# Picking expert numbers: VectorE compares and sums 25 columns, GpSimd multiplies and folds 50 to 25

### What does this kernel compute?

```python
sv, si = lax.top_k(sc, PEER_TOPK)                     # 8 heads, 2 halves, best 16 of 128 keys
cand = sv[:, :, 0, :, None] + sv[:, :, 1, None, :]    # sums of pairs
cidx = si[:, :, 0, :, None] * N_KEYS + si[:, :, 1, None, :]
fv, fi = lax.top_k(cand, PEER_TOPK)                   # best 16 pairs: value and place
eidx = jnp.take_along_axis(cidx, fi, axis=-1)         # expert numbers at these places
gate = jax.nn.softmax(fv, axis=-1)
```

### What does the change do?

The compare stays on VectorE. The product and a fold (columns 25 to 49 added onto 0 to 24) move to GpSimd, and VectorE sums 25 columns. Two semaphores couple the engines: `s_eq` tells GpSimd that the places are compared, `s_pk` tells VectorE that they are folded. The three parts of each batch of heads become two, and the parts of a selection are 12 in place of 15, spread anew over the groups. The selection of the first token tile (`select_pair`) is as it was.

```diff
-NPART = 15
+NPART = 12
-SEL_AT = {1: (0,), 2: (1, 2), 3: (3, 4), 4: (5, 6), 5: (7,), 6: (8,), 7: (9,), 8: (10,), 9: (11,), 10: (12,),
-          11: (13,), 12: (14,)}
+SEL_AT = {1: (0,), 2: (1, 2), 3: (3, 4), 4: (5, 6), 7: (7, 8), 10: (9, 10), 12: (11,)}
+LONE_AT = {1: (0, 1, 2), 2: (3, 4, 5, 6), 4: (7, 8, 9, 10, 11), 5: (12, 13), 6: (14, 15), 7: (16, 17), 8: (18,),
+           11: (19, 20), 13: (21, 22), 15: (23,)}
+PICKS_BEFORE = [0, 0, 3, 6, 7]
+PICKS = 10
...
-                elif part in (6, 9, 12):
-                    h0 = part - 6
+                elif part in (6, 8, 10):
+                    h0 = 3 * (part - 6) // 2
...
-                        ch.done(V.tensor_tensor(
+                        V.tensor_tensor(
                             pick[:, 0:w, :, :].rearrange("p h r c -> p (h r) c"),
...
-                            iota[:, 0:NCAND].unsqueeze(1).to_broadcast([P, 16 * w, NCAND]), ALU.is_equal))
+                            iota[:, 0:NCAND].unsqueeze(1).to_broadcast([P, 16 * w, NCAND]), ALU.is_equal)\
+                            .then_inc(s_eq, 1)
-                        ch.done(V.tensor_tensor(pick[:, 0:w, :, :], pick[:, 0:w, :, :],
-                                                cidx[:, h0:h0 + w, :].unsqueeze(2)
-                                                .to_broadcast([P, w, 16, NCAND]), ALU.mult))
...
-                        ch.done(V.tensor_reduce(eidx[:, h0:h0 + w, :], pick[:, 0:w, :, :], X, ALU.add))
+                        dve.wait_ge(s_pk, PICKS * l + PICKS_BEFORE[i] + (part - 5) // 2)
+                        ch.done(V.tensor_reduce(eidx[:, h0:h0 + w, :], pick[:, 0:w, :, 0:NCAND // 2], X, ALU.add))
...
-                            for part in (2 * q - 2, 2 * q - 1):
+                            for part in LONE_AT.get(q, ()):
                                 select(l, NDB + part // NPART, part % NPART)
...
+            def pick_numbers(l, i):
+                H = HEADS[SEL_ORDER[i]]
+                for b, h0 in enumerate(range(0, H, 3)):
+                    w = min(3, H - h0)
+                    g = PICKS * l + PICKS_BEFORE[i] + b + 1
+                    pool.wait_ge(s_eq, g)
+                    nc.gpsimd.tensor_tensor(pick[:, 0:w, :, :], pick[:, 0:w, :, :],
+                                            cidx[:, h0:h0 + w, :].unsqueeze(2).to_broadcast([P, w, 16, NCAND]),
+                                            ALU.mult).then_inc(s_pks, 1)
+                    pool.wait_ge(s_pks, g)
+                    nc.gpsimd.tensor_tensor(pick[:, 0:w, :, 0:NCAND // 2], pick[:, 0:w, :, 0:NCAND // 2],
+                                            pick[:, 0:w, :, NCAND // 2:NCAND], ALU.add).then_inc(s_pk, 1)
...
+            for i in range(1, NTILE):
+                pick_numbers(0, i)
             gather_rows(0)
```

More of the change, by code:

```diff
@@ L566, in build @@
         s_selT = sem("selection_transposed")
+        s_eq = sem("places_compared")
+        s_pks = sem("candidates_multiplied")
+        s_pk = sem("candidates_folded")
         s_slT = sem("selection_T_ready")
@@ L1668, in select @@
                             .to_broadcast([P, 16 * w, NCAND]),
-                            iota[:, 0:NCAND].unsqueeze(1).to_broadcast([P, 16 * w, NCAND]), ALU.is_equal))
-                elif part in (7, 10, 13):
-                    h0 = part - 7
+                            iota[:, 0:NCAND].unsqueeze(1).to_broadcast([P, 16 * w, NCAND]), ALU.is_equal)\
+                            .then_inc(s_eq, 1)
+                elif part in (7, 9, 11):
+                    h0 = 3 * (part - 7) // 2
                     w = min(3, H - h0)
                     if w > 0:
-                        ch.done(V.tensor_tensor(pick[:, 0:w, :, :], pick[:, 0:w, :, :],
-                                                cidx[:, h0:h0 + w, :].unsqueeze(2)
-                                                .to_broadcast([P, w, 16, NCAND]), ALU.mult))
[L1677 to L1680, removed]
-                        ch.done(V.tensor_reduce(eidx[:, h0:h0 + w, :], pick[:, 0:w, :, :], X, ALU.add))
+                        dve.wait_ge(s_pk, PICKS * l + PICKS_BEFORE[i] + (part - 5) // 2)
+                        ch.done(V.tensor_reduce(eidx[:, h0:h0 + w, :], pick[:, 0:w, :, 0:NCAND // 2], X, ALU.add))
                 if part == NPART - 1:
@@ L2155, in _ @@
             lo_run(T_WQ[1], T_WQ[1] + N_WQ + 3)
+            for i in range(1, NTILE):
+                pick_numbers(1, i)
             gather_rows(1)
```

### What did one profiled run look like?

How to read it: one execution, slowest core, us unless ns; L and a number is a source line. 1 busy time by engine, 2 the same in 40 slices (tenths; PEclk the granted TensorE clock), 3 DMA queues, 4 the chain that set the end, 5 groups by cost and what they waited for, 6 DMA issues and landing times.

```text
span 3423.3 us, 48906 instructions
## 1 busy us (share of the span) xinstructions
PE 3190.8 (93%) x18193; PEld 2911.7 (85%) x18193; DVE 2745.0 (80%) x5402; ACT 1473.5 (43%) x2305; POOL 1190.5 (35%) x766
## 2 busy tenths in 40 slices
PE   8899997888999999999988879889889999999999
PEld 7788897888888888888878478888878888888888
DVE  6546399888788888888868937998778888888887
ACT  4653215888333333333332132288853333333332
POOL 2122320000355555555542033100015555555554
PEclk9997998999999999999999989999999999999999
DMA  3112223544999999999951232245469999999997
GB/s 124 48 62 65 87 63 95 192 175 160 331 380 370 360 369 358 361 367 357 369 151 54 11 83 69 69 154 198 178 222 380 368 365 360 368 359 368 360 362 269
DMA packets 425212, 807.82 MB, mean 236 GB/s; under 512 B 234176, under 2 KB 259328, under 8 KB 421504
## 3 DMA queue, kind: packets, MB, share of 16 engines
q1 hardware_dynamic: 318496, 453.12, 39.4%
q0 software_dynamic: 94560, 344.45, 27.1%
q10 hardware_dynamic: 11920, 7.12, 1.4%
HBM read 729.52 MB, written 76.08 MB: 235 GB/s over the span
## 4 chain that ended last, share of the span: by engine, by line
PE 72%; DVE 16%; ACT 7%; issue 3%; DMA 2%; ACTq 0%; DVEq 0%
PE bank L905 31%; PE bank L893 25%; PE bank L646 11%; DVE cv L2054 2%; PE bank L876 2%; ACT oh L1118 1%; ACT dist L1113 1%; ACT ring L1059 1%; DVE oh L1699 1%; DMA units_ahead<-ga 1%; DVE oh L1694 1%; ACT stage L1191 1%; DVE si L1530 1%; PE bank L788 1%; DVE sc L1532 1%
## 5 line engine op out<-in xcount | busy, mean ns | idle before, releaser
L893 PE MATMUL bank<-hh,ring 128*128 128x384 f32 x4096 | 1103.0, 342 | 47.3 <-ACT ga L1153 23.8
L2107 POOL DMA_INDIRECT rows<-in_utab,gidx x320 | 450.1, 1407 | 1092.3 <-ACT stage L1191 663.6
L905 PE MATMUL bank<-ring,wh 128*128 128x512 f32 x3072 | 828.4, 391 | 0.4 <-DVE wl L1726 0.4
L1708 DVE TENSOR_TENSOR ring<-raw,ring 128x1024 fp32r<-128x1024 f32 x506 | 616.9, 1222 | 255.1 <-ACT ring L1059 253.9
L893 PEld LDWEIGHTS bank<-hh,ring 128*128 128x128 f32 x4096 | 753.9, 191 | 58.3 <-issue 48.3
L1059 ACT ACTIVATE ring<-raw 128x1024 fp32r<-128x1024 f32 x598 | 622.1, 1053 | 174.6 <-PE bank L893 96.4
L893 PE MATMUL bank<-hl,ring 128*128 128x384 f32 x2048 | 692.5, 338 | 0.0
L905 PEld LDWEIGHTS bank<-ring,wh 128*128 128x128 f32 x3072 | 574.4, 188 | 112.0 <-DVE ring L1708 0.7
L2107 POOL DMA_INDIRECT rows<-in_vtab,gidx x320 | 490.8, 1534 | 368.8 <-DVE acc L1748 316.6
L646 PE MATMUL bank<-hh,ring 128*128 128x272 f32 x2752 | 499.3, 300 | 65.3 <-DVE hl L1486 48.9
L1153 ACT ACTIVATE ga<-bank 128x384 f32<-128x384 f32 x256 | 124.3, 485 | 985.9 <-PE bank L893 971.9
(11 more groups left out here) (316 smaller groups left out, 2997.8 us busy)
## 6 DMA issues: line engine op xcount, KB each, us to landing
raw<-in_stream SPq DMA_DIRECT2D x342, 512.0 KB, 5.7
raw<-in_vtab SPq DMA_DIRECT2D x256, 512.0 KB, 8.1
gate_matrix<-stage SPq DMA_DIRECT2D x24, 2048.0 KB, 10.7
gt<-gate_matrix SPq DMA_DIRECT2D x256, 192.0 KB, 9.8
units_ahead<-ga SPq DMA_DIRECT2D x96, 192.0 KB, 4.4
gv<-units_ahead SPq DMA_DIRECT2D x96, 192.0 KB, 9.1
rows<-in_utab,gidx POOLq DMA_INDIRECT x320, 8.1
rows<-in_vtab,gidx POOLq DMA_INDIRECT x320, 7.9
```

The costliest lines, as they stand in the source:

```text
L893: m = T.matmul(PB[1][:, (e + 1) % 2, 0:ND], w[:, ring_slot(t), k * P:(k + 1) * P], h[:, k, 0:ND], start=(k == 0 and i == 0), stop=(k == KC ...
L905: m = T.matmul(psum[c][:, a, :], w[:, v_n % WSLOT, c * P:(c + 1) * P], v[:, ring_slot(t), 512 * a:512 * a + 512], start=(v_n == 0 and i == ...
L1708: V.tensor_tensor(ring_lo[:, ring_slot(t), :], raw[raw_buffer(t)][:], ring_hi[:, ring_slot(t), :].bitcast(F32), ALU.subtract).then_inc(s_l ...
L2107: nc.gpsimd.indirect_dma_start(out=rows[:, g % ROW_SLOTS, :], out_offset=None, in_=vtab if is_v else utab, in_offset=bass.IndirectOffsetOn ...
```

### How fast was the old version?

| what | us |
|---|---|
| median of 3 runs | 3427.59 |
| span of the profiled execution | 3423.3 |
| busy PE / DVE / ACT / POOL | 3190.8 / 2745.0 / 1473.5 / 1190.5 |
| gate stage of layer 0, first 16 groups (562 to 663): PE / DVE / ACT busy | 86.08 / 92.19 / 86.86 |
| second 16 groups (663 to 765): PE / DVE / ACT busy | 89.94 / 85.16 / 84.72 |
| third 16 groups (765 to 867): PE / DVE / ACT busy | 84.70 / 86.05 / 83.57 |
| POOL subtraction of 128x1024, L2088, mean of 92 | 2.469 |

### Did it help?

Run time went up by 1.9%.

The changed kernel takes 3488.19 us (median of 4 runs, 3488.03 to 3498.05) against 3426.24 us before (4 runs, 3420.39 to 3430.05). The ratio is 1.0192, with a 95% interval of 1.0178 to 1.0206 (the medians alone give 1.0181): 62 us slower, where 3439 us and a range of 3416 to 3465 us had been forecast.

A forecast was written before the change was run, and what follows sets the result against it. The prediction took TensorE, VectorE and ScalarE as nearly balanced in the gate stage, the chain of waits passing between them. Hold-up losses in three stretches, less about 8 us gained, made +6 us a layer, +12 us in all: 3439 us, range 3416 to 3465.

The forecast's parts named there:

- mechanism: Gate stage: VectorE and GpSimd hold each other up; a VectorE one-hot meeting the product waits up to 5.8 us, again for the fold.
- GpSimd's time: Gate stage: product and fold on GpSimd take about 8.7 us per three-head batch, 5.8 us per two-head batch, some 75 us a layer.
- The price per column: GpSimd's product and fold in the gate stage, priced from its subtraction: 2.47 us for 1024 columns.
- The first wrong step: Gate stage: 2 to 4 us lost in each of three stretches, more in the third, little where VectorE is ahead.
- the gain: Third stretch of the gate stage: two products and halves of two or three sums leave the chain, about 8 us a layer.
- the new spread of the parts: Gate stage, order of the selection parts over the groups: the prediction has no term for it.
- The rival of the prediction: Gate stage: engines scarcely meet, the chain loses 5 to 8 us a layer, 3414 us; chance 0.17 for faster by over 0.2%.

### Why was the prediction right in its mechanism and wrong in its size?

**The main cause.** While GpSimd multiplies and folds, VectorE's one-hots stand still, and TensorE, which takes its work in a fixed order, waits behind them (96.2 us in place of 43.1 us). In the changed kernel the same 576 one-hot instructions took 116.3 us longer than before; with GpSimd's product and fold cut to 2 columns of one row per head, and everything else kept, they took their old time and the kernel took 3428.7 us in place of 3488.2 us. So the hold-up costs 59.5 us, nearly the whole of the 62 us; the other two terms, below, all but cancel each other.

With the longer waits came a slower TensorE: the granted clock of the first 101 us of the gate stage fell from 0.95 to 0.90 of full speed and the 1536 gate products took 221.9 us in place of 201.3 us; with GpSimd's work cut these were 0.95 and 199.2 us. How much of the 59.5 us comes by this way was not separated.

**The mechanism was right.** The prediction said that the two engines hold each other up, from one place in the trace before, where a compare on VectorE took 3.91 us in place of 1.82 us beside GpSimd's subtractions. These 2 us of a 3423 us trace showed the mechanism. The Trainium skill, page "SBUF — State Buffer", section "SBUF: two separate sides", states it as a rule: GpSimd shares one pair of SBUF ports with VectorE, "an exclusive lock, not a bandwidth split", taken for the whole instruction by whichever starts first, and VectorE needs it in its 2-port mode, or with two SBUF inputs while GpSimd reads SBUF. The trace agrees: the one-hots with two tiles as input went from 1.22 to 5.90 us beside a product, five that compare a tile with a column per partition from 1.37 to 8.11 us, and a GpSimd fold that found a two-input one-hot running took 3.21 us in place of 2.35 us. No row shows which mode the one-tile compares run in, only that they are held.

**GpSimd's time was right, in part by luck**: 75 us a layer were estimated, 75.9 us were measured (103.5 + 48.3 us in two layers). But each product also waits out the instruction that VectorE has just begun. Cut to 6 columns, a product took 1.12 us (590.15 to 591.26 us, where the one-hot begun just before it ended at 591.21 us), and a fold that no two-input instruction delayed took 0.20 us. Without some 0.9 us of waiting in each of the 20 products and in 8 of the folds, GpSimd's own work comes to about 63 us a layer, an estimate from these rows. The price per column taken from its subtraction was too high (2.4 ns, against 2.0 ns in a fold of 1200 columns that took 2.35 us), and the waiting, which the prediction did not count, made up for it.

**The first wrong step was how much of the hold-up reaches the end.** The prediction took a net 2 to 4 us as lost in each stretch of 16 groups, more in the third, on the ground that one-hots were ready 3.35 us before use at the first product and that "little [is] lost where VectorE is ahead"; with the gain set against it, this made +12 us in all. Measured, the three stretches of layer 0 grew by 10.0, 8.5 and 13.4 us, and by 10.0, 8.6 and 13.5 us against the kernel with GpSimd's work cut. VectorE was held for 6.7 us by each batch of three heads and 4.4 us by each of two, and each stretch has three or four batches: 18, 18 and 22 us. With only the first batch of each selection left to GpSimd in full, the kernel was 32.6 us above the one with all cut, and with only the later batches in full 26.6 us: the batches for which the prediction counted little made 45% of the loss. Leads are not free in a stage where three engines are each busy for at least 83.57 us of a stretch of about 102 us. A likely reason, argued and not shown by itself: VectorE may be two groups ahead at most, and the lead that one hold-up uses up is not there for the next. Of each us held, about 0.66 us reached the end in the first batches and 0.40 us in the later ones, loosely measured. Hold-up less gain came to 43.6 us, where 12 us had been forecast.

**The second wrong step was the gain, set at about 8 us a layer and taken as given against the kernel before.** The size was good, within some 7 us: with the new spread in both, VectorE doing all the work took 3444.6 us and VectorE relieved of it 3428.7 us, 15.9 us or 8 us a layer. But the prediction gave the new spread of the parts no price. With product and sums all on VectorE and only the spread new, the kernel took 3444.6 us against 3425.0 us: 20 us (16 to 27) that eat the gain, for a term that the prediction put at nothing without a word. The ledger from before to after is +20 (spread) - 16 (work taken off) + 59.5 (hold-up) = +63 us, against 62 us measured beside another set of runs of the kernel before.

**A part of the price of the spread** is a wait that the prediction did not see: the choice for the 32-token tile closes in group 4 of the last 16, before ScalarE has made its exponentials (18.7 us in two waits in the profile). Moved one group later, 13.2 us of wait remained and the time fell by 5.9 us, within the measurement's interval; where GpSimd's work was cut the same move brought 6.7 us, clear of the noise in 10 runs each. The rest of the 20 us was not taken apart. In the kernel with the product and sums back on VectorE, the compare and the product also stand in one group, which is part of the spread as tried.

**The rival of the prediction**, that the engines scarcely meet and the time falls to 3414 us, did not come about: each of the 20 products held a one-hot. And with this spread of the parts it could not have reached 3414 us: even with GpSimd's work almost taken away the kernel took 3428.7 us, and 3422.1 us with the closing part one group later, a ratio of 0.9996 (0.9986 to 1.0005) to before.

### What carries over to other kernels?

Before work goes from VectorE to GpSimd, look in the trace for a place where both run at once and compare VectorE's durations there with those of the same shape elsewhere; one stretched instruction is enough to doubt the move. If they hold each other up, the work is not taken off VectorE but lengthened: 4 us of product and sum became 6.7 us of standstill, in the middle of what TensorE was waiting for. And price the new order of the parts by itself: here it cost more (20 us) than the work taken off was worth (16 us).

### What did the runs show of the hardware that was not expected?

- A hold-up is booked as duration, not as idle time: VectorE's idle time ahead of its one-hots hardly moved (39.9 to 40.7 us), and its busy time rose by 50 us although it had 68 us less to do. More busy time was lost time here, at the same busy share of 80%.
- Instructions of very little work are held as well as large ones: compares of 128x128, 0.26 us each when five take 1.28 us on the chain, stood for up to 4.9 us.
- The lock, if that is what it is, is asked for again by each instruction. A one-hot waiting behind the product ran between product and fold; when it was a two-input one, the fold took 3.21 us in place of 2.35 us.
- GpSimd's hand-over itself costs VectorE's one-hots nothing in this stage: with 40 instructions of 6 columns or less and all semaphores in place, the one-hots took 131.0 and 117.1 us, against 131.2 and 117.0 us without them.
- GpSimd is held as well, even by what VectorE has only just begun: products of 6 columns took 1.12 us each, against 0.20 us for a fold of 6 columns beside a small one-hot.
